# A decoder layer on one core: root's table, the first query part and two kinds of copies in other places of the order

## The chip, the core and the metric

The kernel runs on one NeuronCore of a Trainium2 chip. The metric is the device time of one execution in microseconds (us), taken as the median over several runs. The profile is of one execution and has its own time.

The engines are PE (TensorE: matmuls and transposes, with its weight loads PEld), DVE (VectorE), ACT (ScalarE), POOL (GpSimd) and SP (SyncE, which issues the loads). They run side by side, each through its own list of instructions, and wait for each other by semaphores.

## The reference, cut to what matters

```python
def reference(x, ...):                       # x: 1 x 256 x 2048, float32
    n = rmsnorm(h, attn_norm_w)
    proj = n @ w_in                          # c_q 512, c_kv 256, k_rope 64, q_nsa 1024, kv 3 x 256, gates 48
    y_mla = mla_attention(...)               # 8 heads, causal
    y_nsa = nsa_attention(...)               # 16 heads in 2 groups: compressed, selected and window branches
    y = concat([rmsnorm(y_mla), rmsnorm(y_nsa)])
    h = h + y @ w_o
    n = rmsnorm(h, mlp_norm_w)
    h = h + square(relu(n @ w_up)) @ w_down  # hidden size 8192
    return rmsnorm(h, final_norm_w)
```

In the sparse attention, 15 compressed blocks of keys and values come out of a small MLP (GELU between two projections). The selected branch and the window branch see the whole sequence here, so each is a causal softmax with its own keys.

## The kernel before

**Weights in chunks.** All weights pass through the core in chunks of up to 128 x 2048 float32, numbered in order. SP loads a chunk into one of four `raw` buffers (L374, L377, L405). ACT copies it, rounded, into `w_hi`, its high part (`split_hi`, L580; in the MLP's loop L587). DVE subtracts and writes the rest into `w_lo`, its low part (`split_lo`, by way of `low`, L872). PE then multiplies three times: high by high, low by high, high by low (L1372, L1373, L1376; for the query chunks L1661, L1662, L1665). There are two split buffers, so ACT's copy of chunk c waits for PE's last use of chunk c-2 (`w_used`). Some chunks are split in two halves of 1024 columns; then the first half waits for `w_half`, the use of half the chunk, where PE gives that signal.

**The chunks here.** 21, 23, 25, 27 hold the first weights of the compression MLP (products on L1691, L1692); 22, 24, 26, 28 to 32 those of the sparse attention's queries, in four parts of two chunks each; 33 to 40 the half of `w_o` that belongs to the latent attention, 41 to 48 the other half; from 49 on the MLP.

**The order.** `PLAN` is one table of steps that ACT, DVE and PE each walk through; each takes of a step what is its own. Its entries are:

- `("hi", (c, half))`, `("lo", (c, half))`: ACT's and DVE's part of splitting a chunk;
- `("w", c)`, `("q", (c, part))`: PE's products of a chunk, or a quarter of them;
- `("m", i)`: a quarter of the latent keys' high and low parts, `kh` and `knL`;
- `("c", i)`: query part i. DVE scales it out of PSUM into `qfa` or `qfb` (L1115), ACT copies the high part into `q2a` or `q2b` (L758, two halves of 64 partitions), DVE subtracts (L872, two halves) and counts `q_lo`. Parts 0 and 1 share the buffer `qfa`;
- `("k", name)`: single pieces of work. `gelu0` to `gelu2` and `turn` are the GELU and its transposition; `project` the MLP's second projection, which DVE copies out of PSUM; `small_values` copies the compressed values into `vcmp` as high, high and low (L1155, L1156, L872); `out` scales query parts 2 and 3; `norm_n` the root of the sparse heads' mean square: ACT loads the table of Sqrt by a dummy activation (L750) and takes the root (L752), DVE goes on (L1094 to L1097);
- `("a", (n, t))`: DVE adds a finished block of `y @ w_o` to the residual (L1108), times that root for the sparse half;
- `("s", i)`: attention step i.

**An attention step.** `STEPS` has 48 entries: 8 latent heads, then for each pair of sparse heads slc, win, slc, win, cmp. Slot i of the pipeline does different steps on different engines. PE computes the scores of step i (L1579 to L1583, L1600, L1601), transposes the softmax weights of step i-4 into bank 6 (L1618, cmp L1613) and multiplies the turned weights of step i-5 with the values into bank 7 (L1645, L1646, cmp L1632). DVE masks the scores and takes the minima (L1021), and scales the weights of step i-2 (L1041 to L1052). ACT copies the turned weights of step i-4 out of bank 6 (L686, L688), copies finished outputs out of bank 7 (`ysb`, L698), makes their high part (L700) and their squares (L702), and takes the exponentials of step i-1 (L707, L708). Between the slots stand quarters of the `w_o` products and the halves of the next chunk.

The two waits of PE that belong together in a slot are these:

```python
                j = i - LAG
                ...
                    if j >= 1:
                        pe.wait_ge(pt_out, j)
                ...
                j = i - LAG - 1
                ...
                    pe.wait_ge(pt_out, j + 1)
                    if u and (kind == "mla" or (branch == 0 and h % 2 == 0)):
                        pe.wait_ge(y_out, u)
```

`pt_out` counts copies of turned weights, `y_out` copies of outputs (`ysb`). POOL sums the squares of the outputs (L508; ACT's next `ysb` but one waits for it), builds the tables of the sparse heads' position biases (L524, from `q_lo` 2 on) and does other small work.

Of the kernel before, what the change touches and what calls it, by code (L numbers as in the profile page):

```python
# [11 lines left out]
ACT = mybir.ActivationFunctionType  # L12
# [38 lines left out]
CMP = (21, 23, 25, 27)  # L51
A_IN = (22, 24, 26, 28, 29, 30, 31, 32)
# [14 lines left out]
STEPS = [("mla", h, h, 0) for h in range(MH)]  # L67
for _u in range(MH, 16):
    _a = 2 * (_u - MH)
    STEPS += [("slc", _u, _a, 0), ("win", _u, _a, 1), ("slc", _u, _a + 1, 0), ("win", _u, _a + 1, 1), ("cmp", _u, _a, 2)]  # L70
NMLA = MH
LAG = 4
# [10 lines left out]
PLAN = [("hi", (CMP[0] + 1, 0)), ("lo", (CMP[0] + 1, 0)), ("keys", 0), ("hi", (CMP[0] + 1, 1)), ("lo", (CMP[0] + 1, 1)), ("keys", 1),  # L83
        ("k", "rotary")]
for _c in range(CMP[0], A_IN[3] + 1):
    PLAN += [("w", _c)]
    for _half in range(2):
        PLAN += [(part, (_c + 1, _half)) for part in ("hi", "lo") if _c > CMP[0]]
        PLAN += [("rope", _c - A_IN[0])] if _c - A_IN[0] in (0, 1) and _half == _c - A_IN[0] else []
        PLAN += [("k", ("gelu1", "gelu2")[_half])] if _c == A_IN[3] else []  # L90
    PLAN += [("k", "values")] if _c == A_IN[0] else []
    PLAN += [("m", _c - CMP[1])] if 0 <= _c - CMP[1] < 4 else []
    PLAN += {CMP[1]: [("k", "rotary_k"), ("k", "rows")], CMP[2]: [("c", 0)], CMP[3]: [("k", "gelu0")], A_IN[3]: [("k", "turn")]}.get(_c, [])
_s = 0
for _c in A_IN[4:]:
    PLAN += [("q", (_c, 0)), ("q", (_c, 1)), ("hi", (_c + 1, None))]
    PLAN += [("lo", (_c + 1, None)), ("k", "project"), ("c", 1)] if _s == 0 else []
    PLAN += [("s", _s), ("q", (_c, 2)), ("q", (_c, 3))] + [("lo", (_c + 1, None))] * (_s > 0) + [("s", _s + 1)]
    _s += 2
assert _s == NMLA  # L100
PLAN += [("k", "out"), ("s", NMLA), ("k", "small_values")]
_s = NMLA + 1
ASIDE = {6: [("c", 2)], 11: [("c", 3)]}


def _step(s):

    if s > len(STEPS) + LAG:
        return [("k", "norm_n")] if s == len(STEPS) + LAG + 2 else []
    return [("s", s)] + ASIDE.get(s - NMLA, [])  # L110


ORDER = (((0, "hi", 0), (1, "lo", 0), (1, "hi", 1), (2, "lo", 1)), ((0, "hi", 0), (0, "lo", 0), (1, "hi", 1), (2, "lo", 1)))
for _c in range(WO_M, WO_N + 4):
    for _n, _part in enumerate((0, 2, 1, 3) if _c != WO_N + 3 else (0, 1, 2, 3)):
        PLAN += [("q", (_c, _part))]
        if _n == 2 and (_c - WO_M) % 4 == 3:
            PLAN += [("a", ((_c - WO_M) // 4, 0))]
        PLAN += [(part, (_c + 1, half)) for at, part, half in ORDER[_c == WO_N + 3] if at == _n]
        PLAN += _step(_s)  # L120
        if _n == 3 and (_c - WO_M) % 4 == 3:
            PLAN += [("a", ((_c - WO_M) // 4, 1))]
        _s += 1
# [12 lines left out]
def build(nc, a, out):  # L136
    with ExitStack() as ctx:
# [103 lines left out]
        def bank(b, n=512, p0=0, p1=P):  # L241
            return ps[p0:p1, b, 0:n]
# [5 lines left out]
        def sems(*names):  # L248
            return [ctx.enter_context(nc.semaphore(n)) for n in names]
# [42 lines left out]
        rest_ok, sqrt_ok, sqrt_table, root_n = sems("rest_ok", "sqrt_ok", "sqrt_table", "root_n")  # L292
# [272 lines left out]
        def _(act):  # L565
# [42 lines left out]
            for c in range(2, 8):  # L608
# [3 lines left out]
                if c in (5, 6):  # L612
                    t = c - 5
# [62 lines left out]
            act.activation(blk[:, :, :, 0:2 * NC].rearrange("p y k n -> p (y k) n"),  # L676
                           blkf[:, :, :, :].rearrange("p y k n -> p (y k) n"), ACT.Copy).then_inc(blk_hi, 1)

            def slot(i):
                j = i - LAG  # L680
                if 0 <= j < len(STEPS):
                    act.wait_ge(pt_t, j + 1)
                    if j >= 2:
                        act.wait_ge(o_t, j - 1)
                    if STEPS[j][0] == "cmp":
                        act.activation(probR[0:96, j % 2, 0:T], bank(6, T, 0, 96), ACT.Copy).then_inc(pt_out, 1)  # L686
                    else:
                        act.activation(probT[:, j % 2, 0:SEEN], bank(6, SEEN), ACT.Copy).then_inc(pt_out, 1)  # L688
                j = i - LAG - 1
                if j >= 0 and LASTSTEP[STEPS[j][1]] == j:  # L690
                    u = STEPS[j][1]
                    act.wait_ge(o_t, j + 1)
                    if u == 0:
                        act.wait_ge(blk_ok, 1)
                    if u >= 2:
                        act.wait_ge(y_lo, u - 1)
                        act.wait_ge(sq_sum, u - 1)
                    act.activation(ysb[:, u % 2, :], bank(7, T), ACT.Copy).then_inc(y_out, 1)  # L698
                    act.wait_ge(y_out, u + 1)
                    act.activation(yT[:, u, 0, :], ysb[:, u % 2, :], ACT.Copy,  # L700
                                   scale=wcols[:, PRM["y"] + u:PRM["y"] + u + 1]).then_inc(y_hi, 1)
                    act.activation(sq[:, u % 2, :], ysb[:, u % 2, :], ACT.Square).then_inc(y_sq, 1)  # L702
                both = {"mla": 1, "slc": 2}.get(STEPS[i - 1][0], 0) if 0 < i <= len(STEPS) else 0
                for n in range(SOFT[i - 1], SOFT[i - 1] + both) if both else ():
                    act.wait_ge(score_m, n + 1)
                    p = prob[:, n % RING, :]
                    act.activation(p[:, 0:P], p[:, 0:P], ACT.Exp, scale=-1.0, bias=nmax[:, n, 0:1], accum_out=den[:, n, 0:1])  # L707
                    act.activation(p[:, P:SEEN], p[:, P:SEEN], ACT.Exp, scale=-1.0, bias=nmax[:, n, 1:2],  # L708
                                   accum_out=den[:, n, 1:2]).then_inc(exp_ok, 1)
                if i - 1 in PIECES:  # L710
                    p = PIECES[i - 1]
                    act.wait_ge(cs_sub, p + 1)
                    part = pc[:, 2 * p:2 * p + 2, :, :, :].rearrange("p i t e n -> p (i t e n)")
                    act.activation(part, part, ACT.Exp, scale=-1.0).then_inc(cs_exp, 1)

            for kind, i in PLAN:
                if kind == "hi":
                    split_hi(*i)
                elif kind == "s":
                    slot(i)  # L720
                elif kind == "keys":
                    act.wait_ge(kv_t, i + 3)
                    act.activation(k2h[:, 2 * i:2 * i + 2, :], pairs(bank(i)), ACT.Copy).then_inc(k_hi, 1)
                elif kind == "rope":
                    act.wait_ge(qp_t, i + 1)
                    for e in range(2):
                        r = slice(64 * e, 64 * e + 64)
                        m = act.activation(qs[r, 2 * i:2 * i + 2, e, :], pairs(bank(2 + i, 512, 64 * e, 64 * e + 64)), ACT.Copy)
                    m.then_inc(qs_hi, 1)
                elif kind == "m":  # L730
                    act.wait_ge(kn_out, 4)
                    act.wait_ge(kv_t, 4)
                    act.activation(kh[:, 2 * i:2 * i + 2, :], knT[:, 2 * i:2 * i + 2, :], ACT.Copy).then_inc(kh_ok, 1)
                elif i == "rotary_k":
                    act.wait_ge(qp_t, 3)
                    act.activation(kpT[:, :], bank(6, T), ACT.Copy).then_inc(qp_out, 1)
                elif i == "values":
                    act.wait_ge(w_used, UKV_V + 1)
                    act.activation(v_sb[:, 1, :], flat[:, 3072:4096], ACT.Copy).then_inc(v_rest, 1)
                elif i == "gelu0":  # L740
                    act.wait_ge(w_used, CMP[3] + 1)
                    act.activation(h1b[:, :, :], ps[32:32 + 2 * NC, 4:6, 0:CMP_HID], ACT.Copy).then_inc(g_low, 1)
                elif i == "gelu1":
                    act.wait_ge(g_sum, 1)
                    act.activation(h1a[:, :, :], h1c[:, :, :], ACT.Square).then_inc(g_sq, 1)
                elif i == "gelu2":
                    act.wait_ge(g_in, 1)
                    act.activation(h1b[:, :, :], h1b[:, :, :], ACT.Tanh, scale=float(np.sqrt(2 / np.pi))).then_inc(g_th, 1)
                elif i == "norm_n":
                    act.activation(rc[:, 3:4], ones[:, :], ACT.Sqrt).then_inc(sqrt_table, 1)  # L750
                    act.wait_ge(ysum_ok, 2)
                    act.activation(rn[:, :], ssq[:, 8:10], ACT.Sqrt).then_inc(root_n, 1)  # L752
                elif kind == "c":
                    act.wait_ge(q_in, i + 1)
                    high, full = queries(i)
                    for e in range(2):
                        r = slice(64 * e, 64 * e + 64)
                        act.activation(high[r, e, :, :], full[r, :, :], ACT.Copy).then_inc(q_hi, 1)  # L758
# [22 lines left out]
            for c in range(MLP0 + 1, LOOP0):  # L781
# [4 lines left out]
                if c in (MLP0 + 3, MLP0 + 4):  # L786
                    t = c - MLP0 - 3
# [1090 lines left out]
```

## Time and profile before

| | |
|---|---|
| median of 3 runs | 1056.49 us (1056.43 to 1059.41) |
| the profiled execution | 1055.03 us |
| its span, first to last instruction | 1053.2 us |
| busy in the span: PE, PEld | 1036.9 us (98%), 896.5 us (85%) |
| DVE, ACT, POOL | 636.6 us (60%), 503.6 us (48%), 98.3 us (9%) |
| mean granted clock of TensorE | 0.998 of full speed |
| moved by DMA | 190.42 MB, 181 GB/s |

The profiled execution's time is its span and 1.83 us around it. Busy times count an engine's instructions; PE's matmuls overlap, so a PE that is busy without a gap may still have a small pause between two starts. In timelines, the bracket behind an instruction is the time that its engine was idle before it, and who ended that. An instruction shown with x2 stands for two in a row.

### The profile page before, as it was taken

The page shows a single profiled execution, that of the slowest core. Times are in us where ns is not written, and L with a number is a line of the kernel's source. Part 1 is how long each engine was busy: PE and PEld are TensorE (multiplying, and loading weights), DVE is VectorE, ACT ScalarE, POOL GpSimd, SP SyncE. Part 2 cuts the span into 40 slices and gives each one's busy share as a digit, 9 for nine tenths or more (in the row PEclk, how much of TensorE's full clock was granted, in tenths as well). Part 3 has the DMA queues.
Part 4 walks back from the last instruction along what each step waited for, and adds up shares of the span by engine and source line. Part 5 has one row for each costly group of instructions (what it writes and reads, how often), then busy time and mean ns, then how long its engine had stood idle before and what let it go on. Part 6 is the DMA issues. An engine that isn't in the chain of part 4 may idle for free.

```text
span 1053.2 us, 14374 instructions
## 1 busy us (share of the span) xinstructions
PE 1036.9 (98%) x5627; PEld 896.5 (85%) x5627; DVE 636.6 (60%) x761; ACT 503.6 (48%) x630; POOL 98.3 (9%) x153
## 2 busy tenths in 40 slices
PE   8999999999999999999999999999999999999996
PEld 7889999888878888888888888888888888888885
DVE  4655985988855555555555456545554655655666
ACT  4655855877754643344334334333433433433434
POOL 2135110643200100000000000000000000000002
PEclk9999999999999999999999999999999999999999
DMA  9576672342335556665565556656565556655662
GB/s 329 179 202 200 211 240 85 121 150 93 119 114 173 188 171 195 199 194 177 190 196 195 182 183 196 198 183 183 193 199 183 185 190 199 190 177 192 198 200 80
DMA packets 89137, 190.42 MB, mean 181 GB/s; under 512 B 8758, under 2 KB 29964, under 8 KB 88716
## 3 DMA queue, kind: packets, MB, share of 16 engines
q1 hardware_dynamic: 88668, 189.41, 56.4%
q10 hardware_dynamic: 432, 0.52, 0.2%
q8 instruction: 23, 0.38, 0.1%
q14 instruction: 14, 0.11, 0.0%
HBM read 187.82 MB, written 2.10 MB: 180 GB/s over the span
## 4 chain that ended last, share of the span: by engine, by line
PE 94%; DVE 3%; ACT 2%; issue 1%; DMA 0%; DVEq 0%; ACTq 0%
PE ps L1788 23%; PE ps L1372 15%; PE ps L1373 15%; PE ps L1376 15%; PE ps L1791 12%; PE ps L1645 1%; PE ps L1618 1%; PE ps L1661 1%; DVE w_lo L872 1%; PE ps L1662 1%; PE ps L1665 1%; PE ps L1445 1%; PE ps L1646 1%; ACT w_hi L580 1%; PE ps L1496 1%
## 5 line engine op out<-in xcount | busy, mean ns | idle before, releaser
L872 DVE TENSOR_TENSOR w_lo<-raw,w_hi 128x2048 fp32r<-128x2048 f32 (+4 forms) x198 | 401.4, 2030 | 352.3 <-ACT w_hi L587 289.3
L587 ACT ACTIVATE w_hi<-raw 128x2048 fp32r<-128x2048 f32 x119 | 228.1, 1917 | 399.3 <-PE ps L1376 200.7
L1788 PE MATMUL ps<-xT,w_hi 128*128 128x512 f32 x1024 | 279.4, 394 | 0.0
L1788 PEld LDWEIGHTS ps<-xT,w_hi 128*128 128x128 f32 x1024 | 176.1, 189 | 24.2
L1791 PEld LDWEIGHTS ps<-xT,w_lo 128*128 128x128 f32 x1024 | 157.1, 189 | 21.7
L1372 PE MATMUL ps<-w_hi,hidT 128*128 128x512 f32 x448 | 174.7, 390 | 0.0
L1373 PE MATMUL ps<-w_lo,hidT 128*128 128x512 f32 x448 | 174.5, 390 | 0.0
L1791 PE MATMUL ps<-xT,w_lo 128*128 128x256 f32 x1024 | 163.0, 281 | 0.0
L1376 PE MATMUL ps<-w_hi,hidT 128*128 128x512 f32 x448 | 138.2, 390 | 0.0
L580 ACT ACTIVATE w_hi<-raw 128x1024 fp32r<-128x1024 f32 (+3 forms) x75 | 103.9, 1391 | 67.1 <-PE ps L1376 41.6
L1376 PEld LDWEIGHTS ps<-w_hi,hidT 128*128 128x128 f32 x448 | 84.1, 188 | 17.6
L1373 PEld LDWEIGHTS ps<-w_lo,hidT 128*128 128x128 f32 x448 | 84.1, 188 | 17.2
L1372 PEld LDWEIGHTS ps<-w_hi,hidT 128*128 128x128 f32 x448 | 84.1, 188 | 17.1
L549 POOL TENSOR_TENSOR h_sb<-h_sb,fw 128x1024 f32<-128x1024 f32 x2 | 6.2, 3114 | 676.5 <-ACT sink L823 676.5
L1372 PE MATMUL ps<-w_hi,yT 128*128 128x512 f32 x128 | 54.0, 422 | 2.2 <-DVE w_lo L872 2.2
L1373 PE MATMUL ps<-w_lo,yT 128*128 128x512 f32 x128 | 50.2, 392 | 0.0
L1372 PE MATMUL ps<-w_hi,xT 128*128 128x512 f32 x112 | 39.7, 355 | 0.0
L1376 PE MATMUL ps<-w_hi,yT 128*128 128x512 f32 x128 | 39.7, 392 | 0.0
L1373 PE MATMUL ps<-w_lo,xT 128*128 128x512 f32 x112 | 37.9, 349 | 0.0
L1661 PE MATMUL ps<-xT,w_hi 128*128 128x256 f32 x128 | 36.8, 287 | 0.6 <-DVE w_lo L872 0.6
L1662 PE MATMUL ps<-xT,w_hi 128*128 128x256 f32 x128 | 36.2, 283 | 0.0
L1665 PE MATMUL ps<-xT,w_lo 128*128 128x256 f32 x128 | 36.2, 283 | 0.0
(337 smaller groups left out, 1272.9 us busy)
## 6 DMA issues: line engine op xcount, KB each, us to landing
raw<-in_w_up SPq DMA_DIRECT2D x64, 1024.0 KB, 5.2
raw<-in_w_down SPq DMA_DIRECT2D x64, 1024.0 KB, 5.4
raw<-in_w_o SPq DMA_DIRECT2D x16, 1024.0 KB, 5.5
raw<-in_w_in SPq DMA_DIRECT2D x8, 1024.0 KB, 5.3
raw<-in_w_in SPq DMA_DIRECT2D x8, 816.0 KB, 4.4
raw<-in_w_in SPq DMA_DIRECT2D x6, 832.0 KB, 9.0
raw<-in_mla_w_uq SPq DMA_DIRECT2D x12, 256.0 KB, 4.7
raw<-in_mla_w_ukv SPq DMA_DIRECT2D x4, 512.0 KB, 4.8
```

Source lines behind the costliest of these rows:

```text
L580: act.activation(w_hi[:, split_slot(c), w0:w1], raw[:, raw_slot(c), w0:w1], ACT.Copy)\
L587: act.activation(w_hi[:, j % SPLIT, :], raw[:, j % RAW, :], ACT.Copy).then_inc(hi_done, 1)
L872: return dve.tensor_tensor(dst, src, high.bitcast(F32), ALU.subtract)
L1372: pe.matmul(o, stationary(0, b, t), w_hi[:, slot, w], start=first, stop=False)
L1373: pe.matmul(o, stationary(0, b, t), w_lo[:, slot, w], start=False, stop=False)
L1376: m = pe.matmul(o, stationary(1, b, t), w_hi[:, slot, b * width + n0:b * width + n1], start=False, stop=last)
L1445: m = pe.matmul(flat[:, LOW[t] + n0:LOW[t] + n1], of_x(part, 2 * c + b, t), w_part[:, split_slot(c), CW * b + n0:CW * b + n1], start=c == ...
L1661: pe.matmul(o, w_hi[:, s, w], xT[:, 0, k, :], start=k == 0 and f == 0, stop=False)
L1662: m = pe.matmul(o, w_hi[:, s, w], xT[:, 1, k, :], start=False, stop=False)
L1665: m = pe.matmul(o, w_lo[:, s, w], xT[:, 0, k, :], start=False, stop=k == KT - 1 and f == 1)
L1788: pe.matmul(both, w_hi[:, slot, 512 * b + P * f:512 * b + P * f + P], xT[:, :, k0 + b, :], start=start and b == 0, stop=False)
L1791: m = pe.matmul(ps[:, b0 + f, 0:T], w_lo[:, slot, 512 * b + P * f:512 * b + P * f + P], xT[:, 0, k0 + b, :], start=False, stop=stop and b ...
```

## The change

Four edits in the order of the work. No instruction is added or left out, and PE, POOL and SP keep their lists as they are.

- `("c", 0)`, the first query part, goes from behind chunk 25's products to behind chunk 30's low half, ahead of `project`.
- `small_values` goes from behind attention step 8 to before step 4.
- In the steps of `EARLY`, 9 to 12, ACT copies the turned weights at a place of its own, `("t", s)`, ahead of the halves of the next chunk; the rest of the step stays where it was.
- The load of Sqrt's table goes from `norm_n` to behind step 49.

```diff
-    PLAN += {CMP[1]: [("k", "rotary_k"), ("k", "rows")], CMP[2]: [("c", 0)], CMP[3]: [("k", "gelu0")], A_IN[3]: [("k", "turn")]}.get(_c, [])
+    PLAN += {CMP[1]: [("k", "rotary_k"), ("k", "rows")], CMP[3]: [("k", "gelu0")], A_IN[3]: [("k", "turn")]}.get(_c, [])
...
-    PLAN += [("lo", (_c + 1, None)), ("k", "project"), ("c", 1)] if _s == 0 else []
+    PLAN += [("lo", (_c + 1, None)), ("c", 0), ("k", "project"), ("c", 1)] if _s == 0 else []
+    PLAN += [("k", "small_values")] if _s == 4 else []
...
-PLAN += [("k", "out"), ("s", NMLA), ("k", "small_values")]
+PLAN += [("k", "out"), ("s", NMLA)]
 _s = NMLA + 1
+EARLY = range(NMLA + 1, NMLA + 5)
...
-    return [("s", s)] + ASIDE.get(s - NMLA, [])
+    return [("s", s)] + ASIDE.get(s - NMLA, []) + [("k", "root_table")] * (s == len(STEPS) + 1)
...
+        PLAN += [("t", _s)] if _s in EARLY else []
         PLAN += [(part, (_c + 1, half)) for at, part, half in ORDER[_c == WO_N + 3] if at == _n]
         PLAN += _step(_s)
...
-            def slot(i):
-                j = i - LAG
+            def turned(j):
                 if 0 <= j < len(STEPS):
                     act.wait_ge(pt_t, j + 1)
...
+
+            def slot(i):
+                if i not in EARLY:
+                    turned(i - LAG)
                 j = i - LAG - 1
...
+                elif kind == "t":
+                    turned(i - LAG)
...
+                elif i == "root_table":
+                    act.activation(rc[:, 3:4], ones[:, :], ACT.Sqrt).then_inc(sqrt_table, 1)
                 elif i == "norm_n":
-                    act.activation(rc[:, 3:4], ones[:, :], ACT.Sqrt).then_inc(sqrt_table, 1)
                     act.wait_ge(ysum_ok, 2)
```

DVE's list from the low halves of chunk 26 on, before:

```order
L872 TENSOR_TENSOR w_lo<-raw,w_hi 128x1024 [waits hi_done]
L872 TENSOR_TENSOR knL<-knT,kh 128x512 [waits kh_ok]
L1115 TENSOR_TENSOR qfa<-ps,rrow 128x512 [waits w_used]
L872 TENSOR_TENSOR q2a<-qfa,q2a 64x512 [waits q_hi] x2
L872 TENSOR_TENSOR w_lo<-raw,w_hi 128x1024 [waits half_hi]
```

and, in the changed kernel, DVE's list from chunk 30's low half (2048 columns) to the first half of c1:

```order
L881 TENSOR_TENSOR w_lo<-raw,w_hi 128x2048 [waits hi_done]
L1124 TENSOR_TENSOR qfa<-ps,rrow 128x512 [waits w_used]
L881 TENSOR_TENSOR q2a<-qfa,q2a 64x512 [waits q_hi] x2
L1153 CAST kc_108<-ps 128x2x15 [waits k_t]
L881 TENSOR_TENSOR kc_108<-ps,kc_108 128x2x15 [waits dve_c]
L1156 TENSOR_REDUCE cmx<-ident 30x2
L1159 TENSOR_SCALAR h1a<-ps,cmx 30x2x64 [waits half_ok]
L1159 TENSOR_SCALAR h1a<-ps,cmx 30x2x64
L1124 TENSOR_TENSOR qfa<-ps,rrow 128x512 [waits q_lo,w_used]
```

The first pair of `qfa` and `q2a` rows is c0: it stood between the `knL` of chunk 25 and chunk 27's first half, and now stands ahead of the projection's copies. ACT's two `q2a` copies move in the same way.

ACT's list around step 10, from the last exponential of step 9 (`w_hi` is chunk 34's second half), before:

```order
L708 ACTIVATE prob,den<-prob,nmax 128x256
L580 ACTIVATE w_hi<-raw 128x1024 [waits w_used,raw_in1]
L688 ACTIVATE probT<-ps 128x384 [waits o_t,pt_t]
L698 ACTIVATE ysb<-ps 128x256 [waits sq_sum,y_lo,o_t]
L700 ACTIVATE yT<-ysb,wcols 128x256 [waits y_out]
```

and in the changed kernel:

```order
L714 ACTIVATE prob,den<-prob,nmax 128x256
L690 ACTIVATE probT<-ps 128x384 [waits o_t,pt_t]
L583 ACTIVATE w_hi<-raw 128x1024 [waits w_used,raw_in1]
L704 ACTIVATE ysb<-ps 128x256 [waits sq_sum,y_lo,o_t]
L706 ACTIVATE yT<-ysb,wcols 128x256 [waits y_out]
```

`probT`, the turned weights, and the half have changed places; `ysb` stays behind both. The same happens at step 9. Steps 11 and 12 have no half of ACT's between them and the step before, and ACT's list is the same there.

ACT's list at the table's new place, from the turned weights of step 49 on, in the changed kernel:

```order
L690 ACTIVATE probT<-ps 128x384 [waits o_t,pt_t]
L758 ACT_TABLE_LOAD
L758 ACTIVATE rc<-ones 128x1
L583 ACTIVATE w_hi<-raw 128x1024 [waits w_used,raw_in3]
L690 ACTIVATE probT<-ps 128x384 [waits o_t,pt_t]
L688 ACTIVATE probR<-ps 96x256 [waits o_t,pt_t]
```

The load and its dummy activation stood behind chunk 45's two halves, right before the root; they now stand ahead of chunk 44's second half.

## Rows read from the trace of the kernel before

**Rows 1.** Stretches: length, busy PE, PEld, DVE, ACT, POOL (instructions), clock, DMA share.
```profile
120.00:150.00 30.00, 29.44 (x244) 28.73 (x243) 27.15 (x34) 21.59 (x28) 0.00 (x0) 1.00 0.79 248
...
300.00:315.00 15.00, 12.81 (x61) 10.30 (x61) 8.16 (x12) 6.96 (x10) 0.74 (x1) 1.00 0.34 103
315.00:1040.00 725.00, 725.00 (x3678) 617.24 (x3677) 403.89 (x248) 292.06 (x202) 9.68 (x3) 1.00 0.59 186
```

**Rows 2.** Timeline, PE: start, duration, line, operation, count, [idle before <- releaser].
```profile
142.52 0.28 PE L1692 MATMUL ps<-w_lo,blk 128*64 128x256 f32 x1
143.37 0.39 PE L1661 MATMUL ps<-xT,w_hi 128*128 128x256 f32 x1 [0.56 <-DVE w_lo L872]
143.59 0.28 PE L1662 MATMUL ps<-xT,w_hi 128*128 128x256 f32 x1
```

**Rows 3.** Timeline, DVE: c0 and chunk 27's two low halves.
```profile
136.10 0.68 DVE L1115 TENSOR_TENSOR qfa<-ps,rrow 128x512 f32<-128x512 f32 x1
137.48 1.40 DVE L872 TENSOR_TENSOR q2a<-qfa,q2a 64x512 fp32r<-64x512 f32 x2 [0.70 <-ACT q2a L758]
139.22 2.36 DVE L872 TENSOR_TENSOR w_lo<-raw,w_hi 128x1024 fp32r<-128x1024 f32 x2 [0.34 <-ACT w_hi L580]
```

**Rows 4.** Timeline, ACT: high halves of chunks 27 and 28.
```profile
138.12 2.01 ACT L580 ACTIVATE w_hi<-raw 128x1024 fp32r<-128x1024 f32 x2
...
140.56 2.00 ACT L580 ACTIVATE w_hi<-raw 128x1024 fp32r<-128x1024 f32 x2
```

**Rows 5.** Timeline, DVE: softmax of step 2 and chunk 31's low half.
```profile
163.13 0.29 DVE L1021 CUSTOM_DVE_ANT_0 prob<-ps,mask 128x128 f32<-128x128 f32 x1 [3.37 <-PE ps L1583]
...
164.36 2.28 DVE L872 TENSOR_TENSOR w_lo<-raw,w_hi 128x2048 fp32r<-128x2048 f32 x1
```

**Rows 6.** Timeline, ACT: chunk 31's high half.
```profile
159.32 1.90 ACT L580 ACTIVATE w_hi<-raw 128x2048 fp32r<-128x2048 f32 x1
```

**Rows 7.** Timeline, ACT: between steps 9 and 10.
```profile
195.04 1.04 ACT L580 ACTIVATE w_hi<-raw 128x1024 fp32r<-128x1024 f32 x1
195.99 0.47 ACT L688 ACTIVATE probT<-ps 128x384 f32<-128x384 f32 x1
196.36 0.37 ACT L698 ACTIVATE ysb<-ps 128x256 f32<-128x256 f32 x1
```

**Rows 8.** Timeline, PE: step 11.
```profile
196.51 0.55 PE L1618 MATMUL ps<-ident,prob 128*128 128x128 f32 x3 [1.55 <-ACT probT L688]
196.89 0.65 PE L1645 MATMUL ps<-probT,v_sb 128*128 128x256 f32 x2
```

**Rows 9.** Timeline, ACT: from the table's new place (ahead of 297.37) to its old.
```profile
297.37 1.05 ACT L580 ACTIVATE w_hi<-raw 128x1024 fp32r<-128x1024 f32 x1
299.38 0.49 ACT L688 ACTIVATE probT<-ps 128x384 f32<-128x384 f32 x1 [0.95 <-PE ps L1618]
301.64 0.38 ACT L686 ACTIVATE probR<-ps 96x256 fp32r<-96x256 f32 x1 [1.78 <-PE ps L1613]
...
306.95 1.28 ACT L750 ACT_TABLE_LOAD   x1
```

**Rows 10.** Timeline, DVE: the root, the add and chunk 45's second low half.
```profile
307.17 0.15 DVE L1086 TENSOR_SCALAR ssq<-ps 128x2 f32<-128x2 f32 x1
...
308.65 0.17 DVE L1094 RECIPROCAL rn<-rn 128x2 f32<-128x2 f32 x1 [1.12 <-ACT rn L752]
...
309.44 1.28 DVE L1108 SCALAR_TENSOR_TENSOR h_sb<-ps,rn,h_sb 128x1024 f32<-128x1024 f32 x1
310.64 1.22 DVE L872 TENSOR_TENSOR w_lo<-raw,w_hi 128x1024 fp32r<-128x1024 f32 x1
```

**Rows 11.** Timeline, PE: end of chunk 44's third quarter, start of chunk 45.
```profile
307.72 0.62 PE L1376 MATMUL ps<-w_hi,yT 128*128 128x512 f32 x2
...
311.90 0.50 PE L1372 MATMUL ps<-w_hi,yT 128*128 128x512 f32 x1 [2.19 <-DVE w_lo L872]
```

**Rows 12.** Timeline, POOL: second bias table.
```profile
151.56 3.20 POOL L524 TENSOR_SCALAR bias_odd<-dist 128x384 f32<-128x384 f32 x1
```

## The prediction

> **What bounds the kernel now.** I read the busy time by stage first. Over most of the run the tensor engine never stops: from 315 to 1040 us PE is busy 725.00 of 725.00 us at a granted clock of 1.00, that is 2.4 GHz [rows 1]. Nothing that leaves PE fed there can change the time, and whatever PE gains earlier arrives at the end undiminished. PE idles in few places before that: 0.56 us between 120 and 150, and 2.19 us between 300 and 315 [rows 1]; the third place is step 11 of the attention, 1.55 us [rows 8]. The timeline of PE, with what ended each idle time, shows these three waits: for a low weight half [rows 2], for a copy of turned attention weights [rows 8], and for another low half [rows 11]. Then I followed back, on DVE and ACT, what held up each releaser. The three waits are what this change works on, so their lengths bound what it can give.
>
> **First query part (c0): out of the queue before chunk 27.** On DVE the step takes 0.68 us (scale), waits 0.70 us for ACT, and takes 1.40 us (two low halves). Then DVE waits 0.34 us more, because ACT's copy of chunk 27's high half stood behind c0's copies: 136.10 to 139.22, 3.12 us in all [rows 3]. Chunk 27's low halves, one kh low half and chunk 28's first low half follow, and for the last of these PE stops. Its matmuls start at 142.52, 143.37 and 143.59 [rows 2], where such matmuls follow each other in 0.12 us (29.44 us over 244 of them in rows 1). So 1.07 - 0.24 = 0.83 us are lost, more than the bracket's 0.56, which counts only emptied pipeline. With c0 gone the DVE queue is up to 3.12 us earlier. The lower bound for the gain: if ACT copied chunk 28's first half no earlier than now (140.56, two copies in 2.00 us [rows 4]), its low half would run from about 141.6 to 142.8, and PE would gain 0.5. But that copy is late for the same reason, since the pair before it began at 138.12 behind c0 [rows 4] and needs of PE only the first half of chunk 26. I take the whole **-0.83**; ends: -0.5 and -0.9. What could take part of it back is the GELU chain, which starts when chunk 27's products end, wherever c0 is; its DVE work stands behind the same low halves and moves with them.
>
> **c0 in its new place.** It now stands behind chunk 30's low half and ahead of the projection and of c1, so all of 0.68 + 0.70 + 1.40 = 2.78 us comes in front of step 0's softmax. Queued behind it are the projection's copies, c1, the softmax of steps 0 and 1, the exponential of step 0 on ACT, and ACT's copy of chunk 31. What hides it: DVE idles 3.37 us before the softmax of step 2, waiting for PE [rows 5], and ACT has chunk 31's high half ready at 159.32 + 1.90 = 161.22 [rows 6], while DVE takes up its low half at 164.36 [rows 5]. So 2.78 fits with 0.6 us left on DVE, and 0.4 us left through ACT. PE needs step 0's softmax only for the scores of step 2. I cost it at **0**. Were the cover gone, the low half of chunk 31 would be late next, and PE's products of that chunk with it. POOL's bias tables wait for q_lo to reach 2, so they start some 5 us later; they are first used in step 8.
>
> **Compressed values' copies.** Three DVE operations of 30x256 move from behind step 8 to before step 4. None can cost more than the 0.68 of a 128x512 operation [rows 3], so 2 us at most. In step 4 DVE waits for PE's scores; where they leave, the next operation waits for ACT's copy of the attention output, so DVE would only idle instead. **0** both ways.
>
> **Turned weights ahead of the high half.** The order shows that only two of the four steps change, 9 and 10; in 11 and 12 no high half stands between. Before step 10 ACT copies 1024 columns from 195.04, then the turned weights from 195.99, then the output ysb from 196.36 [rows 7]. PE's transposes of step 11 wait for the middle one: they start at 196.51, after 1.55 us idle, and its products at 196.89 [rows 8]. With the swap the turned weights go at 195.04 and the transposes at about 195.56, 0.95 earlier. But the products behind them wait also for y_out, that is for ysb (bank 7 has to be emptied), and ysb still stands behind both copies: start 196.36, end 196.73. The products could start at 196.78 instead of 196.89. So PE's wait is cut in two, and the gain is **-0.11**; ends: 0 and -0.95. In step 9 PE does not wait.
>
> **Root's table.** The load takes 1.28 us from 306.95 [rows 9], and DVE, which has the mean square at 307.17 + 0.15 = 307.32, idles 1.12 before the reciprocal at 308.65 [rows 10]. The add follows at 309.44, the second low half of chunk 45 at 310.64 [rows 10], and PE starts at 311.90 after 2.19 idle [rows 11]. In its new place the load is done, so ACT takes the root at about 307.4 and DVE the reciprocal at 307.68: 0.97 earlier. The add, then at 308.47, needs PE's third quarter of chunk 44, whose last matmuls end at 307.72 + 0.62 = 308.34 [rows 11]; it just fits. **-0.97**; ends: -0.5 (should the add still be held) and -1.1 (the root read with no delay, the reciprocal at 307.55). Where it goes, 1.28 + 0.2 us stand before chunk 44's second high half (297.37) [rows 9]. That copy ends at 299.9 instead of 298.4; its low half is needed only in the second half of chunk 44. The next turned weights, copied from 299.38, start 0.5 late; ACT idles 1.78 before the copy after that [rows 9], so PE does not wait.
>
> **Sum.** -0.83 - 0.11 - 0.97 = -1.91. The profiled execution took 1055.03 us, 1.83 around a span of 1053.2; with the change, a span of 1051.3 and 1053.1. The median of the runs is 1056.49, 1.46 above that execution; from it I forecast **1054.6**. 0.3% of it is 3.2 us, about what a measurement can tell from no change: the border is at 1053.3 for faster and 1059.7 for slower.
>
> **Rivals.**
> Full gain from the swap: PE's products start 0.95 earlier, not 0.11, for instance if the copies beside ysb run shorter; for it speaks that the trace puts the wait down to the turned weights alone [rows 8], against it the wait for y_out in the code. 1054.6 - 0.84 = 1053.8.
>
> Slower: the wait comes back at chunk 31. POOL's bias tables, released by c0, now run beside c0's and c1's low halves and the projection. One such build took 3.20 us at 151.56 [rows 12], beside DVE work. If DVE is held for that long, its 0.6 us are gone and chunk 31's low half is 2.6 late: 1054.6 + 2.6 = 1057.2. It decides from 0.6 us of delay on, and turns the sign from 2.5 on. Against it: the row shows POOL lengthened, not DVE, and PE's own lead before chunk 31 is not counted. The Trainium skill (SBUF — State Buffer, "Who interferes with whom") has a VectorE operation with two SBUF inputs and a GpSimd operation that reads SBUF share a port pair, held for a whole instruction by whoever came first. By that rule c0's low halves would wait out POOL's builds.
>
> The load holds ACT for longer than it shows: about 1.4 more would bring the turned weights due at 299.38 to 301.3, and PE's next products wait some 0.6. 1055.2. The rows speak against it: from the load's end, 308.23, to the reciprocal, 308.65, there are 0.42 us with two small activations in them [rows 9, 10]. The Trainium skill (ScalarE: Activation LUTs, "What ACT_TABLE_LOAD costs") counts about 1283 ns for a load and about 1380 ns of drain. The trace agrees with the first.
>
> No gain: all three waits are taken over by the next one in line (the GELU chain, ysb, the add). 1056.4.
>
> **How the numbers follow.** Chances: forecast 0.62, full swap 0.13, slower rival 0.12, longer load 0.08, no gain 0.05. The forecast's own range is 1053.9 to 1055.4, from the ends of the three terms. The range of 8 in 10 takes in most of the full swap, the longer load and no gain, and the smaller half of the slower rival: 1053.2 to 1056.6. Faster by over 0.3%: a third of the full swap, and the tail of the forecast with all ends at their best, 0.12. Slower by over 0.3%: only the far tail of that rival, 0.03. Within: 0.85.
>
> **What would show it.** Right: no idle PE before chunk 28; in step 11 the idle bracket shrinks to about 0.6, with a second wait of about 0.9 before the products, released by ysb; before chunk 45 PE idles about 1.2 instead of 2.19; no new idle time of PE between 150 and 185. Wrong: an idle PE at chunk 31 (the slower rival), products of step 11 straight behind its transposes (full swap), or the add of chunk 44 with an idle DVE before it.

## The result and the profile after

The changed kernel takes 1052.48 us, the median of seven runs (1051.73 to 1053.97). Before took 1056.98 beside it, so the ratio is 0.995, 95% interval 0.9938 to 0.9962. In a second series, run beside a last experiment, it took 1052.10 against 1058.98: 0.994, 0.9928 to 0.9953. That is 4.5 to 6.9 us where 1.9 were forecast, and below the range.

One plain fact is needed to understand the numbers: the runs of before lie in two groups. Of 87 executions, 44 took 1056.4 to 1057.7 us, 41 took 1058.7 to 1060.1, and only two were lower, 1054.09 and 1055.65. The changed kernel shows no such groups. The execution whose trace the prediction read took 1055.03, less than nearly all others.

| | before | after |
|---|---|---|
| profiled execution | 1055.03 us | 1052.04 us |
| span | 1053.2 us | 1050.2 us |
| busy PE, DVE, ACT, POOL | 1036.9, 636.6, 503.6, 98.3 us | 1035.8, 636.4, 503.6, 96.4 us |

The stretches that answer to [rows 1] (length, busy time of PE, PEld, DVE, ACT, POOL with instructions, granted clock, DMA share, GB/s):

```profile
120.00:150.00 30.00, 30.00 (x254) 29.83 (x252) 25.29 (x31) 20.66 (x25) 0.00 (x0) 1.00 0.85 269
300.00:315.00 15.00, 13.71 (x64) 11.06 (x63) 8.41 (x12) 5.47 (x8) 0.74 (x1) 1.00 0.55 164
315.00:1040.00 725.00, 725.00 (x3682) 617.16 (x3681) 406.30 (x252) 293.31 (x205) 9.70 (x3) 1.00 0.58 185
```

PE no longer stops between 120 and 150. Its timeline has the other places: step 11, which answers to [rows 8], and the start of chunk 45, which answers to [rows 11].

```profile
193.40 0.55 PE L1627 MATMUL ps<-ident,prob 128*128 128x128 f32 x3 [0.60 <-ACT probT L690]
194.71 0.67 PE L1654 MATMUL ps<-probT,v_sb 128*128 128x256 f32 x2 [0.76 <-ACT ysb L704]
...
308.91 0.50 PE L1381 MATMUL ps<-w_hi,yT 128*128 128x512 f32 x1 [1.29 <-DVE w_lo L881]
```

The first wait in step 11 is 0.60, the second 0.76 and released by `ysb`. Before chunk 45 PE idles 1.29, where it was 2.19. All three are what the prediction said would be seen. So the forecast mechanisms came, and yet the time is lower.

Laid side by side, the two traces give this account. At 140 us the changed kernel is 1.1 us ahead, from the start alone: the first eight products of weights with x took 2.38 us there and 3.14 before, and x landed 0.2 earlier. Nothing of the change lies ahead of them. By 147 it is 2.17 ahead (c0: 1.09). From 150 to 226 us the lead stays 2.1 to 2.2, and after chunk 45 it is 3.0 (the table: 0.9). That is the whole difference of the spans. It does not explain a difference of medians of 4.5 to 6.9 us. Something that the trace of before does not hold must have cost before 2 to 4 us in most executions.

### The profile page after: what moved, and what is told of

The parts are those of the page before. It is cut to its first block, busy times and chain, and to the rows that moved or that the text cites. A ratio compares the mean times of both kernels' runs of the same rounds, so it can differ in the third digit from the quotient of the medians.

```text
span 1050.2 us, 14374 instructions
## 1 busy us (share of the span) xinstructions
PE 1035.8 (99%) x5627; PEld 895.6 (85%) x5627; DVE 636.4 (61%) x761; ACT 503.6 (48%) x630; POOL 96.4 (9%) x153
## 4 chain that ended last, share of the span: by engine, by line
PE 96%; DVE 2%; ACT 1%; DMA 0%; issue 0%; DVEq 0%; ACTq 0%
PE ps L1797 23%; PE ps L1381 15%; PE ps L1382 15%; PE ps L1385 15%; PE ps L1800 12%; PE ps L1670 1%; PE ps L1671 1%; PE ps L1674 1%; PE ps L1654 1%; PE ps L1627 1%; PE ps L1454 1%; PE ps L1655 1%; PE ps L1507 1%; PE ps L1506 1%; PE ps L1505 1%; PE ps L1610 0%
```

## The experiments

**The four edits, each alone on before.** They ran on one chip beside 29 executions of before, median 1059.05.

c0 alone:

```diff
-    PLAN += {CMP[1]: [("k", "rotary_k"), ("k", "rows")], CMP[2]: [("c", 0)], CMP[3]: [("k", "gelu0")], A_IN[3]: [("k", "turn")]}.get(_c, [])
+    PLAN += {CMP[1]: [("k", "rotary_k"), ("k", "rows")], CMP[3]: [("k", "gelu0")], A_IN[3]: [("k", "turn")]}.get(_c, [])
...
-    PLAN += [("lo", (_c + 1, None)), ("k", "project"), ("c", 1)] if _s == 0 else []
+    PLAN += [("lo", (_c + 1, None)), ("c", 0), ("k", "project"), ("c", 1)] if _s == 0 else []
```

> Before plus the move of the first query part (c0) alone. The two traces put 1.1 us of the change here. Theory A (each edit gives what the two traces show at its place, and the remaining 2.5 us between the medians belongs to no edit): 1.1 us below before, so ratio 0.999, and a trace without idle PE before chunk 28. Rival B (this move also takes away a loss that the profiled execution of before did not have): 3 to 3.6 us below, 0.997. Rival C (any edit that shifts the program does so): also 3 to 3.6 us below, but then the copies of the compressed values alone are 2.5 below too.

Measured: 1055.05 (0.9978, 0.9966 to 0.9989), but with single runs up to 1060.17. PE's idle time before chunk 28 is gone.

The swap alone (`EARLY`, `("t", s)`, `turned`, as in the change):

```diff
+EARLY = range(NMLA + 1, NMLA + 5)
...
+        PLAN += [("t", _s)] if _s in EARLY else []
         PLAN += [(part, (_c + 1, half)) for at, part, half in ORDER[_c == WO_N + 3] if at == _n]
```

> Before plus the swap of the turned weights and the high half in four steps, alone. The two traces differ by 0.06 us across steps 9 to 12. Theory A: within 0.2 us of before, with PE's wait in step 11 cut in two (about 0.6 and 0.8 us). Rival B (the unplaced 2.5 us come from here): about 2.5 us below before, 0.9976. Rival C (any shift of the program): the same 2.5 below, together with the other three.

Measured: 1058.36, 1.000 (0.999 to 1.001), in the same two groups as before.

The table alone:

```diff
+    return [("s", s)] + ASIDE.get(s - NMLA, []) + [("k", "root_table")] * (s == len(STEPS) + 1)
...
+                elif i == "root_table":
+                    act.activation(rc[:, 3:4], ones[:, :], ACT.Sqrt).then_inc(sqrt_table, 1)
                 elif i == "norm_n":
-                    act.activation(rc[:, 3:4], ones[:, :], ACT.Sqrt).then_inc(sqrt_table, 1)
```

> Before plus the early load of the root's table, alone. The two traces put 0.9 us here. Theory A: 0.9 us below before, 0.9991, with about 1.3 us idle PE before chunk 45. Rival B (the unplaced 2.5 us come from here): about 3.4 us below, 0.9968. Rival C: the same, with the other three lower by 2.5 each as well.

Measured: 1056.27 (0.998, 0.9971 to 0.9989), with 1.29 idle before chunk 45.

The compressed values' copies alone:

```diff
+    PLAN += [("k", "small_values")] if _s == 4 else []
...
-PLAN += [("k", "out"), ("s", NMLA), ("k", "small_values")]
+PLAN += [("k", "out"), ("s", NMLA)]
```

> Before plus the three DVE copies of the compressed values in their earlier place, alone. No view of the two traces shows a gain or a loss at either place. Theory A: within 0.2 us of before. Rival B (the unplaced 2.5 us come from here): about 2.5 us below, 0.9976. Rival C (any shift of the program): 2.5 us below here and in the other three.

Measured: 1054.74 (0.9967, 0.9954 to 0.998), all five runs within 1054.52 to 1055.07. It is 2.3 below the middle of before's lower group and 4.5 below that of the upper. Theory A falls, and rival C too: the swap alone moved nothing. The edit that I had costed at nothing gives the lowest median of the four.

The traces of the first three show what it takes away, because their executions had the loss that before's profiled one lacked. Step 11 on PE's timeline, with the table alone:

```profile
196.45 0.55 PE L1619 MATMUL ps<-ident,prob 128*128 128x128 f32 x3 [1.55 <-ACT probT L688]
198.06 0.67 PE L1646 MATMUL ps<-probT,v_sb 128*128 128x256 f32 x2 [1.05 <-ACT ysb L698]
```

The transposes come as in [rows 8]. The products, which there followed after 0.38, wait another 1.05 for `ysb`. ACT's timeline names what `ysb` waits for: POOL's sum of squares.

```profile
195.93 0.47 ACT L688 ACTIVATE probT<-ps 128x384 f32<-128x384 f32 x1
197.53 0.38 ACT L698 ACTIVATE ysb<-ps 128x256 f32<-128x256 f32 x1 [1.13 <-POOL sqacc L508]
```

And POOL's timeline shows why the sum is late. First the trace of before, then the table alone: the sixteen compressed bias tables, the clears and copies of the padded values, and the first of the sums.

```profile
188.48 5.33 POOL L529 TENSOR_SCALAR cbias<-cdist 128x30 f32<-128x30 f32 x16
...
195.51 1.79 POOL L508 TENSOR_TENSOR sqacc<-sqacc,sq 128x256 f32<-128x256 f32 x2
```

```profile
188.42 6.41 POOL L529 TENSOR_SCALAR cbias<-cdist 128x30 f32<-128x30 f32 x16
...
196.53 2.02 POOL L508 TENSOR_TENSOR sqacc<-sqacc,sq 128x256 f32<-128x256 f32 x2
```

The tables take 6.41 us instead of 5.33. Single instructions say where: the last two tables of before, the last two with the table alone, then DVE's two subtractions at that moment, of before and of the table alone.

```profile
193.17 0.29 POOL L529 TENSOR_SCALAR cbias<-cdist 128x30 f32<-128x30 f32 x1
193.42 0.39 POOL L529 TENSOR_SCALAR cbias<-cdist 128x30 f32<-128x30 f32 x1
```

```profile
193.13 0.56 POOL L529 TENSOR_SCALAR cbias<-cdist 128x30 f32<-128x30 f32 x1
193.65 1.18 POOL L529 TENSOR_SCALAR cbias<-cdist 128x30 f32<-128x30 f32 x1
```

```profile
193.10 0.55 DVE L873 SCALAR_TENSOR_TENSOR yT<-ysb,wcols,yT 128x256 fp32r<-128x256 f32 x1
193.58 1.22 DVE L872 TENSOR_TENSOR w_lo<-raw,w_hi 128x1024 fp32r<-128x1024 f32 x1
```

```profile
193.05 0.48 DVE L874 SCALAR_TENSOR_TENSOR yT<-ysb,wcols,yT 128x256 fp32r<-128x256 f32 x1
193.45 1.23 DVE L873 TENSOR_TENSOR w_lo<-raw,w_hi 128x1024 fp32r<-128x1024 f32 x1
```

With the table alone, the subtraction for `yT` runs unhindered in 0.48 and the fifteenth table is held beside it: 0.56 us, where the median of the sixteen is 0.30 to 0.32. That makes the last table start behind `w_lo`'s subtraction (193.65 against 193.45), and it ends at 194.83, when that has ended (194.68). In before's profiled execution it is the subtraction that waits (0.55), the last table starts ahead of `w_lo`, and nothing is held for long. Who comes first is decided by a few hundredths of a microsecond: in the six traces up to here the fifteenth table starts 4.67 to 4.69 us after the first where POOL wins, 4.70 to 4.71 where it loses, and DVE's subtraction for `yT` 4.62 to 4.63 in all six. The Trainium skill (SBUF — State Buffer, "Who interferes with whom") has a rule for this: a VectorE operation with two SBUF inputs and a GpSimd operation that reads SBUF share a port pair, and whoever issues first holds it for the whole instruction. That the one behind is held until the other has ended, the rows show: the last table, 0.20 behind `w_lo`'s subtraction, ends 0.15 after it. That the first to issue wins, they show there; for the fifteenth table the recorded starts alone do not name the winner, since DVE's subtraction is recorded ahead of it in before too (193.10 and 193.17). What sorts all twelve traces with sixteen tables in a row is the distance between the two starts: 19 to 66 ns in the six where the table is not held (before: 66), 71 to 199 ns in the six where it is (table alone: 80).

Behind that wait the clock can fall. The swap alone had 0.59 and 2.00 us idle in step 11, and then these stretches:

```profile
198.00:200.00 2.00, 1.68 (x7) 1.46 (x8) 1.48 (x3) 1.94 (x6) 2.00 (x3) 0.85 0.00 0
200.00:202.00 2.00, 2.00 (x8) 1.69 (x7) 1.57 (x2) 2.00 (x9) 1.86 (x2) 0.50 0.00 0
...
204.00:206.00 2.00, 2.00 (x7) 1.72 (x6) 1.56 (x5) 1.18 (x4) 0.00 (x0) 0.50 0.00 0
206.00:208.00 2.00, 2.00 (x12) 1.64 (x12) 0.71 (x4) 1.27 (x3) 1.60 (x2) 0.94 0.20 25
```

PE is busy throughout at half of its clock, 1.2 instead of 2.4 GHz. Two distances on PE's timeline price the parts: from the products of step 10 to those of step 11 (the wait), and from there to PE's own product of `ones` with POOL's sums, near 213 us (the clock). In the table and below, the latter is called PE's sum.

| kernel | tables on POOL | to products of step 11 | from there to PE's sum |
|---|---|---|---|
| before, profiled | 5.33 | 3.71 | 16.14 |
| copies alone | 5.31 | 3.72 | 16.13 |
| after | 5.30 | 3.69 | 16.15 |
| c0 alone | 6.40 | 4.93 | 16.15 |
| table alone | 6.41 | 4.93 | 17.73 |
| swap alone | 6.40 | 4.92 | 19.32 |

Losing the turn costs 1.22 us, and 0, 1.58 or 3.17 more by the clock. From 1055.03 that gives 1056.3, 1057.8 or 1059.4: the two groups of before, the lower one with no drop or a short one. No execution of before itself that lost the turn was traced, so the assignment of the wait rests on these kernels, which differ from it elsewhere. For the clock there is more: its mean over the whole execution was kept for 80 of the 87 executions. All 38 of the upper group have 0.993 or 0.994, as the swap alone in its trace (0.994). Of the 42 others 31 have 0.996 and eleven 0.997 or 0.998, where before's trace, without a drop, has 0.998.

One thing stays open here. c0 alone and the table alone are 4.0 and 2.8 us below the before beside them, more than the 1.1 and 0.9 that the two traces give them, though both of their traces lost the turn. What they mostly lack is the long drop: eight of c0's twelve executions have a mean clock of 0.997 or 0.998, and so have all eleven of the table's. For c0 alone the size is near that of rival B. Why an edit near 297 us should shorten a drop that comes 100 us earlier, no run shows.

**POOL's order, at the old place of the copies.** If the loss is `ysb` waiting for the sum, it must go when the sum stands ahead of the clears.

```diff
                     m.then_inc(cb_ok, 1)
+                    for u in range(16):
+                        if LASTSTEP[u] + LAG + 1 == i:
+                            sum_squares(u)
                     for e in range(2):
...
-                    if LASTSTEP[u] + LAG + 1 == i:
+                    if LASTSTEP[u] + LAG + 1 == i != NMLA:
```

> Before with one change on POOL alone: the sum of squares that is due in step 8 goes ahead of the two clears and copies of the padded values, so right behind the sixteen compressed bias tables. The compressed values' copies stay at their old place. Theory P (the loss is ACT's ysb of step 10 waiting for that sum, because POOL's tables end 1.1 us late when a DVE operation gets ahead of one of them): the sum ends at about 195.8 even then, before ACT wants it at 196.4, so no second wait of PE in step 11, no drop of its clock: 1054.7 us, about 4 below the upper and 2 below the lower of the two times that before shows, and little spread. Rival Q (the copies' place costs time on DVE itself): as before, 1056.8 to 1059.2.

Measured: 1055.91 (0.9986, 0.9977 to 0.9995), all twelve runs within 1055.40 to 1056.67; before beside it spread from 1054.09 to 1059.81. The tables lost their turn (6.41), yet the products of step 11 came after 3.71. So the wait and the upper group are gone, as theory P said. I had it 1.2 too low: POOL as a whole is still 1.1 late, the next `ysb` waits 1.87 for the next sum, and to its sum near 213 PE takes 16.55 instead of 16.14; it then idles 0.77 for the next softmax weights of DVE, where it was 0.36.

**More work on POOL in the changed kernel.**

```diff
+                    for h in range(4):
+                        link(pool.tensor_scalar(cbias[:, h // 2, :, h % 2, :], cdist[:, :, :], SLOPE[h], None, ALU.mult))
                     for h in range(NH):
```

> The changed kernel with four more of the compressed bias tables on POOL (each built twice, the second time over the first), nothing else. Theory P: POOL's sum comes 1.2 us late or more (4 x 0.3, more where one is held), ysb of step 10 with it, and PE's second wait in step 11 grows from 0.76 to 2 us or more; with or without a drop of the clock behind it 1053.7 to 1057. Rival Q (POOL is off the path there): 1052.5, as the changed kernel.

Measured: 1056.88 (1055.82 to 1059.43), 4.4 above the changed kernel. The second wait of step 11 is 3.04, and in the stretches behind it the granted clock is 0.62 and 0.53. Rival Q falls: POOL is on the path there.

**The changed kernel without the swap** (the edits `EARLY` and `turned` undone):

```diff
-EARLY = range(NMLA + 1, NMLA + 5)
...
-        PLAN += [("t", _s)] if _s in EARLY else []
```

> The changed kernel without the swap of turned weights and high half. The swap's wait is cut in two (0.60 and 0.76 us) where it was 1.55 in one. Theory A: 0.1 to 0.3 us slower than the changed kernel, 1052.6 to 1052.8, with one wait of 1.55 in step 11. Rival R (the swap is what keeps the clock up, by splitting the idle time): the clock of 198 to 206 falls in some runs, 1054 to 1056.

Measured: 1052.31, against 1052.48 and 1052.10 with it. One wait of 1.57 takes the place of the two; products to products takes 3.71 instead of 3.69. No gain of the swap is seen, and it is not what keeps the clock up.

**`ysb` ahead of the high half too**, with the sum first:

```diff
+            def emptied(j):
...
+                    act.activation(ysb[:, u % 2, :], bank(7, T), ACT.Copy).then_inc(y_out, 1)
             def slot(i):
+                j = i - LAG - 1
                 if i not in EARLY:
                     turned(i - LAG)
+                    emptied(j)
...
-                    act.activation(ysb[:, u % 2, :], bank(7, T), ACT.Copy).then_inc(y_out, 1)
...
                 elif kind == "t":
                     turned(i - LAG)
+                    emptied(i - LAG - 1)
```

> The changed kernel, and in the same four steps ACT's copy of the output (ysb) also ahead of the high half, and POOL's sum of step 8 ahead of its clears and copies as above. Theory P: both of ysb's releasers are then early, the products of step 11 follow its transposes at once, and 0.76 us go: 1051.7 us. Rival S (what is behind them, the high half 0.37 later and its low half, becomes late in its place): 1052.1 to 1052.5, with an idle PE before chunk 33's or 34's second half.

Measured: 1051.92 (1051.62 to 1052.77). Products to products takes 2.91, 0.78 less than in the changed kernel, but PE idles 0.74 instead of 0.37 before the first transposes behind its sum near 213. The tables took 6.25 here. Both theories hold in part: half of the gain is given back.

**One DVE operation more.** The sharpest test of the turn: before, with useless work added.

```diff
                     u = STEPS[j][1]
+                    if u == 4:
+                        link(dve.reciprocal(cmx[:, 0:1], ones[:, :]))
                     dve.wait_ge(y_hi, u + 1)
```

> Before plus one more DVE operation, a reciprocal of 128x1 that nobody reads (about 0.2 us with its wait), ahead of the low half of the attention output of step 9. The copies stay at their old place, so DVE has more to do, not less. Theory P (POOL's last two bias tables lose their turn to DVE's two subtractions by some 0.03 us, and are held for as long as these run): both subtractions start 0.2 later, the last two tables are first, the sixteen take 5.3 us and not 6.4, and ysb of step 10 waits for no sum. 1054.8 to 1055.3 us, about 2 below the lower of the two times that before shows. Rival Q (work on DVE ahead of step 10 is what costs): 0.2 slower than before, 1057 to 1059.5.

Measured: 1054.94 (0.9974, 0.9965 to 0.9983), ten of twelve runs at 1054.1 to 1055.3, the other two at 1057.0. The added operation, the two subtractions and the tables:

```profile
192.94 0.15 DVE L1080 RECIPROCAL cmx<-ones 128x1 f32<-128x1 f32 x1
193.14 0.50 DVE L873 SCALAR_TENSOR_TENSOR yT<-ysb,wcols,yT 128x256 fp32r<-128x256 f32 x1
193.57 1.22 DVE L872 TENSOR_TENSOR w_lo<-raw,w_hi 128x1024 fp32r<-128x1024 f32 x1
```

```profile
188.45 5.35 POOL L529 TENSOR_SCALAR cbias<-cdist 128x30 f32<-128x30 f32 x16
```

The kernel is 2.3 us faster with an operation that does nothing, because DVE's subtraction for `yT` starts 0.07 later against the tables (4.69 us after the first of them instead of 4.62, not the 0.2 I expected): the fifteenth table starts 19 ns behind it, and POOL gets its turn. Nothing that counts work on DVE can explain this.

**The copies back in the changed kernel:**

```diff
-    PLAN += [("k", "small_values")] if _s == 4 else []
-PLAN += [("k", "out"), ("s", NMLA)]
+PLAN += [("k", "out"), ("s", NMLA), ("k", "small_values")]
```

> The changed kernel with the compressed values' copies back at their old place, all else as changed. Theory P: the sixteen tables take 6.4 us again, ysb of step 10 waits for POOL's sum, and PE's idle time in step 11 grows from 1.36 to about 2.4 us; with a drop of the clock behind it in some runs. 1.0 us slower than the changed kernel without such a drop and up to 4.5 with it: 1053.5 to 1057, much more spread. Rival Q (the copies cost nothing, the medians differ for another reason): 1052.5.

Measured: 1054.52 (1053.79 to 1056.44), 2.0 above the changed kernel, where 1.0 was expected without a drop of the clock. The tables take 6.41 again, and on PE's timeline:

```profile
194.61 0.55 PE L1626 MATMUL ps<-ident,prob 128*128 128x128 f32 x3 [0.60 <-ACT probT L689]
197.16 0.67 PE L1653 MATMUL ps<-probT,v_sb 128*128 128x256 f32 x2 [2.00 <-ACT ysb L703]
```

From products to products this is 4.94 instead of 3.69, so the trace puts 1.25 on the lost turn, and there is no drop behind it. The rest of the 2.0 lies ahead of the copies: at 30 us this trace is already 0.57 behind the changed kernel's second one and 1.28 behind its first, and in step 10 it still is, by 0.55 and 1.21.

**The changed kernel again, and a better one.** The first has no edit; the second is the kernel with `ysb` ahead of the half, and on POOL

```diff
+                        if h == 8:
+                            sum_squares(3)
                     m.then_inc(cb_ok, 1)
+                    sum_squares(4)
...
-                    if LASTSTEP[u] + LAG + 1 == i:
+                    if LASTSTEP[u] + LAG + 1 == i and u not in (3, 4):
```

> The changed kernel itself once more, beside the next one. If its first result stands: 1051.7 to 1054, median 1052.5, 4.5 us or more below before; sixteen tables in 5.3 us, PE's waits in step 11 0.60 and 0.76. Its start (first head products) may differ from the first profile's by up to 1.3 us, as in the other profiles, if the start belongs to the execution and not to the kernel.

> The changed kernel with ysb too ahead of the high half (as in the run with the sum ahead of the clears), and POOL's sum of step 8 behind the ninth bias table, its next one behind the sixteenth, both ahead of the clears. Theory P: ACT waits for no sum even where a table is held, the products of step 11 follow its transposes at once: 1051.6 us, 0.8 below the changed kernel. Rival S (POOL's clears and copies, later by two sums, or the later high half become the wait instead): 1052 to 1053, with a new idle PE between 197 and 213.

Measured: 1052.10 (1051.85 to 1052.73) and 1051.52 (1051.06 to 1052.40). In the second PE's step 11 has one wait left:

```profile
193.27 0.55 PE L1636 MATMUL ps<-ident,prob 128*128 128x128 f32 x3 [0.46 <-ACT probT L693]
```

No `ysb` waits for a sum, though DVE held two of the last seven tables (3.14 us together). It is the fastest kernel of this study; its lead of 0.6 over the changed one is near the spread of either. The changed kernel's second trace repeats the first from step 9 on (tables 5.32, waits 0.60 and 0.77), but at the start it is 0.7 later (second block of x's transposes at 11.44 against 10.73).

## Why the prediction was wrong

**c0 out of the queue: right, a little short.** Forecast 0.83, measured 1.09 in the two traces, and PE's idle time there is gone. The upper end was 0.9; the 0.2 gained ahead of chunk 28, at 141, was not counted.

**c0 in its new place: right.** The lead of 2.17 stays the same from 150 to 190. The slower rival's wait at chunk 31 did not come.

**The swap: right in mechanism.** Forecast 0.11, measured 0.02 from products to products, and nothing in the run without it. The two waits are those that were foretold (0.60 and 0.76 against 0.6 and 0.9).

**The table: right.** Forecast 0.97, measured 0.9 in wait and lead. The longer load did not come: the dummy activation starts at 296.68, 0.02 after the load's end, so no drain is seen behind it.

**The compressed values' copies: wrong, and this decided.** The step that failed reads: "In step 4 DVE waits for PE's scores; where they leave, the next operation waits for ACT's copy of the attention output, so DVE would only idle instead. **0** both ways." Each half is true for DVE. What I did not ask is who else runs while they do. Beside them POOL builds sixteen tables, with the sum behind these, `ysb` behind the sum, and PE's products behind `ysb`. Alone on before the copies' move is worth 2.3 to 4.5 us; undone in the changed kernel it costs 2.0, of which the trace shows 1.25 in step 11.

**The median: wrong for the same reason.** "The median of the runs is 1056.49, 1.46 above that execution; from it I forecast 1054.6" carried the difference along as if it belonged to every kernel. It was the very loss that the change removes: 1.22 for the wait and up to 3.17 for the clock. With 1.09, 0.02 and 0.9 for the other edits that makes 3.2, 4.8 or 6.4 us; the two series measured 4.5, with before's median in its lower group, and 6.9, with it in the upper. The range missed the result with it, since every case in it was counted from that median. Measured from the profiled execution instead, the sum stands: a span of 1051.3 was forecast, and 1050.2 and 1050.9 were traced, with a start that differs by up to 1.3 us between the traces. Without the start the two traces differ by 1.9, the forecast itself, but that is partly luck: c0 gave 0.26 more, the swap and the table 0.16 less, and 0.06 of the lead went between 190 and 307 us.

**The slower rival** had the right mechanism, POOL and DVE holding each other up. It put it at the wrong tables: in the changed kernel the two builds that it feared take 1.18 each, from 154.34 on, between c0's low halves, which end at 154.24, and c1's, which start at 156.58, and nothing is held. And it gave it the wrong sign: before had that loss elsewhere, and the change takes it away. What it said against itself, "the row shows POOL lengthened, not DVE" [rows 12], was right too. POOL is who loses; what was missing is that ACT and PE wait for POOL.

**Still open:** why the copies shift POOL's fifteenth table at all. The shift arises while they run: from the ninth table's start to the twelfth's, the time of the copies at their old place, there are 1322 to 1325 ns in the five traces without them and 1334 to 1359 ns in the seven with them. The run with the added reciprocal shows that such a shift decides; what makes it no run shows.

## What to carry to other kernels

When the profiled execution is 1.5 us faster than the median, it may lack the very loss that one wants to find; runs in two groups point to a wait that is there in some executions only. An edit that is hidden on its own engine is not free if it decides who comes first at something shared: ask of each moved DVE operation with two SBUF inputs what POOL does at that moment, and who waits for POOL. And sums that another engine waits for belong ahead of clears and copies that are needed much later.

## What the runs showed of the hardware

- A GpSimd operation of 0.29 us took 1.18 us, held from 193.65 until DVE's subtraction of 128x1024 had ended. In twelve traces the table ahead of it went unheld when it started up to 66 ns behind another subtraction of DVE, and was held from 71 ns on.
- After about 2.6 us of idle PE in step 11 the granted clock fell to half for some 3 us (table alone), for some 7 us (swap alone), or not at all (c0 alone, copies back). The same idle time thus cost 0, 1.58 or 3.17 us more.
- The first products ran slowly in every trace, eight in 2.3 to 3.1 us where the next eight take 1.76: two starts lie 0.69 us apart up to a moment between 9.1 and 11.7 us, and 0.38 from then on. At that moment the trace's first record of the granted clock begins, at full speed; ahead of it there is none, and a stretch without a record is printed as 1.00.
- This start differs by 1.3 us between the traces (the second block of x's transposes at 10.73 to 12.06), and by 0.7 between two of one kernel. The six traces without c0's edit have 11.76 to 12.06, the eight with it 10.73 to 12.01; that the start is a matter of the execution alone is not shown.
